# Mixer 1 of a two-block transformer: decay rows turned from summed columns inside projection 5, unit-norm sums behind it, query-key scores inside projection 7

## The edit

In place of `prefix_row` (a product of a broadcast column of log decays with a triangle of ones, which sums and turns at once) the already summed column `gc` is turned by a transpose of a broadcast column. That needs `gc` out of PSUM first, so the rows stand between the two units of projection 5. The sums of squares now stand behind projection 5, the second scores (`qk`) stand between the units of projection 7, and on ScalarE and VectorE the steps around them change their order to fit. The transposes of the rope inputs wait for `lT` instead of `aT`.

```diff
@@ -1527,9 +1527,13 @@
         after(V1, "ld")
         nc.tensor.matmul(ps[:, 5, 0:12], TRIU, ld[:, 0, :], start=True, stop=True)
         nc.tensor.matmul(ps[:, 5, 12:24], ONES, ld[:, 0, :], start=True, stop=False)
-        nc.tensor.matmul(ps[:, 5, 12:24], TRIU, ld[:, 1, :], start=False, stop=True)
-        for h in range(H):
-            prefix_row(3 + h // 2, (h % 2) * SEQ, ld[:, 0, h:h + 1], ld[:, 1, h:h + 1])
+        nc.tensor.matmul(ps[:, 5, 12:24], TRIU, ld[:, 1, :], start=False, stop=True).then_inc(T1.done("cums"), 1)
+
+        def turned_g():
+            after(A1, "gc")
+            rows_of(gc, "rows_g")
+
+        project(5, turned_g)
         after(A1, "sq")
         for c in range(4):
             for tile in range(TILES):
@@ -1537,7 +1541,6 @@
                 last = nc.tensor.matmul(ps[:, 5, o:o + 2], pm_sq[:, c, tile * P:(tile + 1) * P], BLOCKS[:, 0:P:64],
                                         start=True, stop=True)
         last.then_inc(T1.done("sums"), 1)
-        project(5)
 
         def unit_rows():
             after(V1, "bk")
@@ -1555,10 +1558,9 @@
         after(V1, "dec_g")
         after(A1, "gc")
         head_scores("kk", 3, cv[:, 2:4, :], kb)
-        head_scores("qk", 0, cv[:, 2:4, :], cv[:, 0:2, :])
-        project(7)
-
-        after(V1, "aT")
+        project(7, lambda: head_scores("qk", 0, cv[:, 2:4, :], cv[:, 0:2, :]))
+
+        after(V1, "lT")
         after(G1, "rf2")
         for c in range(4):
             for tile in range(TILES):
@@ -1747,13 +1749,14 @@
         hi(5)
         evict(3)
         evict(4)
-        after(T1, "sums")
+        after(T1, "cums")
         nc.scalar.activation(gc, ps[:, 5, 0:24].rearrange("p (a b) -> p a b", a=2), ACT.Copy).then_inc(A1.done("gc"), 1)
+        hi(6, (0,))
+        after(V1, "dec_g")
+        nc.scalar.activation(dT, dT, ACT.Exp).then_inc(A1.done("dec_g"), 1)
         after(V1, "rs")
         nc.scalar.activation(rn, rn, ACT.Sqrt).then_inc(A1.done("root"), 1)
-        hi(6)
-        after(V1, "dec_g")
-        nc.scalar.activation(dT, dT, ACT.Exp).then_inc(A1.done("dec_g"), 1)
+        hi(6, (1,))
         evict(5)
         hi(7)
         evict(6)
@@ -2043,18 +2046,20 @@
         nc.vector.reciprocal(beta, negm).then_inc(V1.done("beta"), 1)
         lo(5)
 
+        after(A1, "gc")
+        after(T1, "rows_g")
+        decays(3, 0, dT, gc, ALU.subtract, ALU.min).then_inc(V1.done("dec_g"), 1)
+        lo(6, (0,))
         after(T1, "sums")
-        after(A1, "gc")
         nc.vector.tensor_scalar(rn.rearrange("p a b -> p (a b)"), ps[:, 5, 32:48], EPS, None,
                                 ALU.add).then_inc(V1.done("rs"), 1)
-        decays(3, 0, dT, gc, ALU.subtract, ALU.min).then_inc(V1.done("dec_g"), 1)
         after(A1, "root")
         nc.vector.reciprocal(rn, rn).then_inc(V1.done("rn"), 1)
         after(V1, "rn")
         nc.vector.tensor_copy(rnx, over(rn, [P, TILES, 8, 64], 3)).then_inc(V1.done("rnx"), 1)
         after(V1, "rnx")
         nc.vector.tensor_tensor(bk, rnx[:, :, 4:8, :], over(beta, [P, TILES, H, 64], 3), ALU.mult).then_inc(V1.done("bk"), 1)
-        lo(6)
+        lo(6, (1,))
         after(V1, "beta")
         nc.vector.tensor_tensor(negm, small[:, :, 4:8], over(par[:, R_IB:R_IB + H], [P, TILES, H], 1),
                                 ALU.add).then_inc(V1.done("ai"), 1)
@@ -2067,10 +2072,11 @@
         nc.vector.tensor_tensor(cv[:, 2:4, :], cv[:, 2:4, :], pair(1), ALU.mult)
         nc.vector.scalar_tensor_tensor(cv[:, 0:2, :], cv[:, 0:2, :], 64.0 ** -0.5, pair(0), ALU.mult,
                                        ALU.mult).then_inc(V1.done("qn"), 1)
-        lo(7)
+        lo(7, (0,))
         after(G1, "dec_g")
         after(T1, "kk")
         score_product(lT, 3, dT).then_inc(V1.done("lT"), 1)
+        lo(7, (1,))
         after(T1, "qk")
         score_product(dT, 0, dT).then_inc(V1.done("aT"), 1)
         lo(8, (0,))
```

More of the change, by code:

```diff
@@ L1233, in build @@
     SOLVE = " ".join(f"pr{r} ad{r}" for r in range(BASE - 2, 0, -1))
-    T1 = steps("mix1_t", "narrow sums rows_n kk_0 kk_1 kk_2 kk qk_0 qk_1 qk_2 qk rope_t rows_a map00 map01 map02 map03 rows_m map10 map11 "
+    T1 = steps("mix1_t", "narrow cums rows_g sums rows_n kk_0 kk_1 kk_2 kk qk_0 qk_1 qk_2 qk rope_t rows_a map00 map01 map02 map03 rows_m map10 map11 "
                          "map12 map13 qk_m_0 qk_m_1 qk_m_2 qk_m o_m trans_d vt rows_s xt_s o_d cb o_s u1 l21 transA u2 o_g transB "
                          "transC")
-    A1 = steps("mix1_a", "narrow silu_qk sq sp_e ea eb sp_l gc root dec_g zero_x dqk silu_v dec_m em exp_d0 exp_d1 lam den tap_x tap_b pT tap_c silu_x "
+    A1 = steps("mix1_a", "narrow silu_qk sq sp_e ea eb sp_l gc dec_g root zero_x dqk silu_v dec_m em exp_d0 exp_d1 lam den tap_x tap_b pT tap_c silu_x "
                          "xs cap_s dec_s silu_s sq_d root_d u1 hiA sq_sm u2 root_sm o_g hiB sq0 root0 hiC")
     V1 = steps("mix1_v", "cq0 cq1 cq2 conv_q ck0 ck1 ck2 conv_k sp_in sp_sgn sp_abs sp_u sp_um sp_em sp_ru sp_corr sp_max "
-                         "sp_l sp dt ld eb1 beta rs dec_g rn rnx bk ai acol kb qn lT aT cv0 cv1 cv2 conv_v tmp_m mf "
+                         "sp_l sp dt ld eb1 beta dec_g rs rn rnx bk ai acol kb qn lT aT cv0 cv1 cv2 conv_v tmp_m mf "
                          "md m0 m1 mt negm mask_d0 dec_m max_d0 nmax_d0 mask_d1 max_d1 nmax_d1 w_m lam0 lam1 "
```

## What the kernel has to compute

```python
def l2norm(t):
    return t * lax.rsqrt(jnp.sum(t * t, axis=-1, keepdims=True) + EPS)

def masked_decay(cum):
    diff = cum[..., :, None] - cum[..., None, :]
    return jnp.exp(jnp.where(causal_tril(), diff, -jnp.inf))

# gated_deltanet
q = l2norm(q.reshape(bsz, seq, GDN_HEADS, GDN_DK)) * (GDN_DK ** -0.5)
k = l2norm(k.reshape(bsz, seq, GDN_HEADS, GDN_DK))
beta = jax.nn.sigmoid(beta_raw)
g = -jnp.exp(a_log) * jax.nn.softplus(a_raw + dt_bias)
gc = jnp.cumsum(heads_to_chunks(g), axis=-1)
decay = masked_decay(gc)
kb = kc * bc
lower = jnp.einsum('nbhcd,nbhmd->nbhcm', kb, kc) * decay * (1.0 - eye)
...
attn = jnp.einsum('nbhcd,nbhmd->nbhcm', qc, kc) * decay
```

## Baseline

| | before |
|---|---|
| median of 3 runs | 2116.46 us |
| the profiled execution, its own time | 2117.29 us |
| its span in the trace | 2115.0 us |
| TensorE busy (PE) | 2084.4 us, 99% |
| VectorE busy (DVE) | 1659.2 us, 78% |
| ScalarE busy (ACT) | 1195.0 us, 57% |
| granted TensorE clock | 0.998 |
| share of TensorE in the chain that ended last | 89% |
| the two table loads of ScalarE near the change (L1753, L1756) | 1.28 us each |
| VectorE idle before L2082, for the rows turned in projection 8 | 0.88 us |

### Its profile

How to read it: one execution, slowest core, us unless ns; L and a number is a source line. 1 busy time by engine, 2 the same in 40 slices (tenths; PEclk the granted TensorE clock), 3 DMA queues, 4 the chain that set the end, 5 groups by cost and what they waited for, 6 DMA issues and landing times.

```text
span 2115.0 us, 33366 instructions
## 1 busy us (share of the span) xinstructions
PE 2084.4 (99%) x12271; PEld 1816.5 (86%) x12282; DVE 1659.2 (78%) x2197; ACT 1195.0 (57%) x1619; POOL 89.0 (4%) x132
## 2 busy tenths in 40 slices
PE   8999999999999999999999999999999999999997
PEld 7888998888888889988888888988888888988886
DVE  6887797888788878878878777877777667877657
ACT  5556566555655565655556546565456455656544
POOL 0000210000000013000000000100000000100000
PEclk9999999999999999999999999999999999999999
DMA  8775432776587644247747765428764545443553
GB/s 321 290 293 186 168 107 80 285 274 255 197 308 278 243 162 135 101 181 299 275 179 295 278 250 216 140 83 321 293 263 162 190 178 218 160 140 140 198 188 149
DMA packets 68341, 448.37 MB, mean 212 GB/s; under 512 B 13600, under 2 KB 16288, under 8 KB 17824
## 3 DMA queue, kind: packets, MB, share of 16 engines
q1 hardware_dynamic: 68256, 447.20, 57.2%
HBM read 444.82 MB, written 2.36 MB: 211 GB/s over the span
## 4 chain that ended last, share of the span: by engine, by line
PE 89%; DVE 5%; ACT 3%; DMA 1%; issue 1%; POOL 0%; SPq 0%; DVEq 0%; ACTq 0%
PE ps L281 28%; PE ps L289 14%; PE ps L426 13%; PE ps L432 7%; PE ps L403 5%; PE ps L310 3%; PE ps L352 1%; PE ps L264 1%; PE ps L270 1%; PE ps L358 1%; PE ps L265 1%; PE ps L353 1%; PE ps L370 1%; PE ps L371 1%; PE ps L375 1%
## 5 line engine op out<-in xcount | busy, mean ns | idle before, releaser
L242 DVE TENSOR_TENSOR w_lo<-raw,w_hi 128x1024 fp32r<-128x1024 f32 x646 | 781.6, 1231 | 233.5 <-ACT w_hi L237 232.8
L237 ACT ACTIVATE w_hi<-raw 128x1024 fp32r<-128x1024 f32 x646 | 667.4, 1050 | 333.6 <-DMA raw<-in_g 128.7
L281 PE MATMUL ps<-hT,w_hi 128*128 128x512 f32 x2688 | 657.0, 391 | 0.3
L281 PEld LDWEIGHTS ps<-hT,w_hi 128*128 128x128 f32 x2688 | 493.1, 188 | 98.1 <-ACT w_hi L237 2.0
L289 PEld LDWEIGHTS ps<-hT,w_lo 128*128 128x128 f32 x2688 | 344.6, 191 | 13.2
L289 PE MATMUL ps<-hT,w_lo 128*128 128x256 f32 x2688 | 348.7, 283 | 0.0
L426 PE MATMUL ps<-w_hi,act_hi 128*128 128x512 f32 x608 | 187.7, 390 | 0.0
L426 PE MATMUL ps<-w_hi,act_lo 128*128 128x512 f32 x608 | 187.3, 389 | 0.0
L2322 DVE SCALAR_TENSOR_TENSOR arena<-arena,cond 128x1024 f32<-128x1024 f32 x144 | 168.5, 1220 | 1.1 <-DMA arena<-in_w_ada 1.1
L432 PE MATMUL ps<-w_lo,act_hi 128*128 128x512 f32 x608 | 162.6, 389 | 0.0
L432 PEld LDWEIGHTS ps<-w_lo,act_hi 128*128 128x128 f32 x608 | 114.1, 188 | 23.8
(11 more groups left out here) (410 smaller groups left out, 2709.5 us busy)
## 6 DMA issues: line engine op xcount, KB each, us to landing
raw<-in_u SPq DMA_DIRECT2D x88, 1024.0 KB, 4.9
raw<-in_d SPq DMA_DIRECT2D x88, 1024.0 KB, 6.9
raw<-in_g SPq DMA_DIRECT2D x87, 1024.0 KB, 4.9
arena<-in_w_ada SPq DMA_DIRECT2D x48, 1536.0 KB, 7.6
raw<-in_w_in SPq DMA_DIRECT2D x54, 1024.0 KB, 4.9
raw<-in_w_out SPq DMA_DIRECT2D x16, 1024.0 KB, 4.9
rows<-in_rows SPq DMA_DIRECT2D x12, 1024.0 KB, 9.0
arena<-in_con SPq DMA_DIRECT2D x1, 1344.0 KB, 11.0
```

The lines of the kernel that those rows point to most:

```text
L237: nc.scalar.activation(hi_of(B, j)[:, 0:width], raw[:, slot, half * UNIT:half * UNIT + width], ACT.Copy).then_inc(unit_hi, 1)
L242: nc.vector.tensor_tensor(lo_of(B, j)[:, 0:width], raw[:, slot, half * UNIT:half * UNIT + width], hi_of(B, j)[:, 0:width].bitcast(F32), AL ...
L281: last = nc.tensor.matmul(o, h_[:, k, c], hT[:, :, 4 * half + k, :], start=(half == k == 0), stop=stop and k == 3)
```

## A guess before measuring

TensorE, busy 99% of the span, was taken as the bound. Per layer, 1.7 us saved less 0.4 us of waits gives 1.3 us, 2.6 us over two: 2113.8 us, range 2111.8 to 2116.3.

## Measured

About level: a run takes 0.47% more time than it did.

The changed kernel takes 2126.14 us (median of 5 runs, 2125.24 to 2127.1) against 2116.46 us for the kernel before in the same comparison: ratio 1.0047, 95% interval 1.0035 to 1.0058. It is 9.7 us slower. The profiled execution took 2125.24 us, with a span of 2123.4 us against 2115.0 and a granted TensorE clock of 0.996 against 0.998. TensorE's busy time grew by 2.4 us (to 2086.8 us) and the time in which it stood by 6.0 us. The 2.4 us are a balance: they hold the work saved, and the work that ran at a lower clock further on.

What follows compares the result with a forecast made beforehand.

Steps and rivals of the forecast that it cites:

- VectorE's new order: VectorE gets the second score product about 1.6 us later, using its slack in projection 8; perhaps 0.2 us lost on TensorE.
- the wait for the masked maps: TensorE's only wait over half a microsecond in these mixers, 1.3 us over both layers, was to stay unchanged.
- What TensorE saves: Per layer, prefix rows of 2.70 us give way to eight column transposes of 1.03 us, saving 1.7 us.
- The wait for the norm factors: Factors ready near 242.8 us, TensorE at their transposes near 242.6: a wait of some 0.2 us per layer.
- Splitting projection 7 for the second scores: Counted among the other moves, which only reorder TensorE's work; no cost was given.
- The second score product: On VectorE, about 1.6 us later, eating slack in projection 8; may cost TensorE another 0.2 us.
- The rival that was named: VectorE reaches maps and weights' low parts too late; TensorE waits over 2 us per layer, near 2117.5 us; no separate chance.

## Looking back

### Why the prediction was wrong

The forecast was a gain of 2.6 us, to 2113.8 us, and the kernel lost 9.7 us. The step that failed was the one on VectorE's new order: it said that the later second score product "eats its slack in projection 8 and may cost TensorE another 0.2 us", and that the wait for the masked maps "stays as it is". The wait for the maps was 2.1 us in the first layer, and a wait of 3.0 us for the solved blocks, which the forecast did not have at all, came in the second. The forecast followed ScalarE, VectorE and TensorE, and left out the DMA queue of SyncE, whose next load of weights starts when VectorE has made the low parts of projection 7.

**The main cause, shown.** The change puts VectorE's subtraction for the second low part of projection 7 behind the first score product, lT. That subtraction frees the buffer for the next load of weights, and the load stands in SyncE's queue ahead of the store that carries lT towards GpSimd, which solves the low blocks of lT. So the load was issued at 253.79 us instead of 250.95, and the store right behind it landed in 6.2 us instead of 3.8. GpSimd's solve began 3.7 us later. In the first layer its end and the mask behind it then held up a small VectorE instruction (2.61 us, 1.14 before) that stands ahead of the masked maps, and TensorE waited 2.1 us for these (before 0.65). In the second the solved blocks themselves came too late, and TensorE waited 3.0 us (before none). With that one subtraction put back ahead of lT, the changed kernel took 2117.11 us. With that one subtraction moved behind lT in the kernel before (2116.6 us in that comparison), it took 2127.47 us. With only the store issued ahead of the load, and every compute engine's program as in the changed kernel, it took 2117.48 us.

**The half clock doubled it.** After each of the two waits the granted clock fell to 0.50 (1.2 GHz) and the same work took 2.9 and 1.7 us more. Waits of 1.0 us and below were not followed by this in any trace of the case. The clock also fell to 0.50 behind TensorE's last matmul in every trace, where the program ends on other engines. The wait of some 7.5 us ahead of TensorE's first matmul was followed by a clock of 1.00. That the two waits bring the low clock about is read from their order in the traces of both slow kernels; no run held the one without the other.

**What TensorE saves: right.** The forecast was 1.7 us per layer: eight turned columns (1.03 us) in place of the prefix rows (2.70 us). From the cumulative sums to the transposes of the norm factors, without the wait ahead of these, TensorE took 244.47 - 230.76 = 13.71 us before and 242.67 - 230.56 = 12.11 us after, which is 1.6 us less.

**The wait for the norm factors: right in kind, too small.** The forecast gave it 0.2 us per layer and the trace has 1.01 us, and 0.51 more ahead of the first scores. The root came when it was expected: it ended at 240.99 us, and the forecast has 241. But from the start of the root to the end of the last norm product the forecast has 1.9 us, and it took 2.85. (Before it was 3.19 us; the forecast read 3.0 there, but its sum goes by the 1.9.) The copy and the product behind the root took 1.18 and 1.10 us and not 0.69 each, for in the new order they run beside GpSimd's mask of the decays (239.53 to 241.93 us) and its rotations. Before, they were done at 240.62 us, ahead of that mask (242.85 us). Of the two small instructions behind them, the first stretched from 0.16 to 0.69 us, while the second, which the mask had held before, shrank from 2.28 to 0.67. With only the decay rows, the sums and the norm steps moved, and the second scores, the low parts of projection 7 and the rope turns as before, the kernel took 2116.39 us, no gain: these two waits ate what was saved.

**Splitting projection 7 for the second scores** was taken as free. It costs TensorE some 0.5 us per layer: from the cumulative sums to the rope turns the changed kernel needs 28.15 us, the one with the second scores back in front of projection 7 (and all else as in the previous paragraph) 27.69 us.

**The second score product: later than forecast, and harmless.** The forecast had it 1.6 us later on VectorE; it began 3.1 us later (255.84 us against 252.70). It was as late (255.83 us) in the changed kernel with the one subtraction put back, which took 2117.11 us, so this delay is not what cost the time.

**The rival that was named** (low parts and maps late, 2117.5 us) had the maps right but not the way to them, nor the solved blocks, nor the clock, and its price was a tenth of what came: 1 us in place of 9.7.

### What to carry to other kernels

An instruction that frees a buffer is also the trigger of a transfer. Before moving it, read what stands behind that transfer in the same queue: a small store on a critical chain should be issued ahead of a large load. That was worth 8.7 us by medians here (2126.14 us, and 2117.48 with only the order of SyncE's queue changed). On an engine with no slack, price a wait together with what follows it. Waits of 2.1 and 3.0 us here were followed by 2.9 and 1.7 us more at a lower granted clock, while those of up to 1 us cost only themselves. When a move makes VectorE and GpSimd run at the same time, take VectorE's lengths from a stretch where both are busy.

### What the runs showed of the hardware

- **A store behind a load in one queue.** Issued 1.9 us behind a load of 1024 KB, the store of lT (two transfers of 256 KB) landed in 3.8 us, issued 0.4 us behind it in 6.2 us, and ahead of it in 3.0 us. These times agree with what the Trainium skill says in "DMA: Bandwidth & Descriptors", section "Queues, rings and completion order": on each DMA engine the descriptors of a queue are consumed in the order of the ring.
- **VectorE held by GpSimd.** A VectorE instruction on 128x8 numbers took 0.17 us alone, and 2.61 us in the first layer of the changed kernel, where it ended 0.03 us behind GpSimd's mask of 2.39 us. It had started 0.19 us ahead of that mask, during the GpSimd copy before it, so it was held through two GpSimd instructions in a row. In the first layer of the kernel before and of the four variants it ended within 0.04 us of the mask as well, and was 1.13 to 2.91 us long. The Trainium skill has this in "SBUF — State Buffer", section "SBUF: two separate sides": the pair of ports that the two engines share is held exclusively for a whole instruction. The traces agree: in the second layer of the changed kernel, where the mask began only behind this instruction, it took 0.17 us again and TensorE did not wait for the maps. No run moved the mask alone.
- **The clock.** It stood at 1.00 through idle gaps of up to 1.0 us in these mixers, and was at 0.50 behind the gaps of 2.1 and 3.0 us in the changed kernel, and of 2.4 and 3.3 us in the kernel before with the one subtraction moved.
